# Transposes of the gated rows in parts of 128 and 384 columns, set between the halves of the next block's row transposes

**Profile.** One profiled execution on the slowest core, in us unless ns is written; L12 is line 12 of the kernel. 1 busy time (PEld: TensorE's weight loads), 2 busy tenths in 40 slices (PEclk: granted clock), 3 DMA queues, 4 the chain that ended last, 5 costly groups with the idle time before them and its releaser, 6 DMA issues. The chain is left out here.

```text
span 2293.5 us, 33701 instructions
## 1 busy us (share of the span) xinstructions
PE 2181.8 (95%) x10675; PEld 1795.7 (78%) x10676; DVE 1487.1 (65%) x2863; ACT 975.8 (43%) x1569; POOL 408.4 (18%) x564
## 2 busy tenths in 40 slices
PE   6999999999899999994889999999999999989998
PEld 5888888888688888883668888888888888867775
DVE  4787778777656666555545566686665666855564
ACT  4433334334432222222435455575555555733332
POOL 1121100110234333232110000000000000023332
PEclk9999999999899999996899999999999999999999
DMA  7111101111634333323795758697775778944431
GB/s 227 57 38 65 64 32 64 64 65 71 220 102 120 141 123 133 102 79 105 270 375 192 261 208 341 241 397 290 290 281 189 291 292 326 343 153 145 155 132 54
DMA packets 160331, 407.12 MB, mean 178 GB/s; under 512 B 18835, under 2 KB 22347, under 8 KB 160014
## 3 DMA queue, kind: packets, MB, share of 16 engines
q1 hardware_dynamic: 138518, 337.17, 41.0%
q0 software_dynamic: 14560, 43.11, 5.5%
q10 hardware_dynamic: 7200, 26.22, 2.8%
HBM read 330.12 MB, written 84.82 MB: 181 GB/s over the span
## 5 line engine op out<-in xcount | busy, mean ns | idle before, releaser
L231 PE MATMUL bank<-w_hi,mix_x 128*128 128x512 f32 x816 | 338.7, 415 | 10.0 <-DMA mix_x<-xT_dram 4.3
L233 PE MATMUL bank<-w_hi,mix_x 128*128 128x512 f32 x816 | 328.2, 402 | 0.0
L232 PE MATMUL bank<-w_lo,mix_x 128*128 128x512 f32 x816 | 328.0, 402 | 0.0
L2166 DVE TENSOR_TENSOR w_lo<-raw,w_hi 128x2048 fp32r<-128x2048 f32 x132 | 296.7, 2286 | 47.8 <-ACT w_hi L2101 47.8
L2066 PE MATMUL bank<-w_hi,x_hi 128*128 128x512 f32 x784 | 305.7, 390 | 2.1 <-DVE x_lo L2158 2.1
L2068 PE MATMUL bank<-w_hi,x_lo 128*128 128x512 f32 x784 | 305.7, 390 | 0.0
L2067 PE MATMUL bank<-w_lo,x_hi 128*128 128x512 f32 x784 | 305.5, 390 | 0.0
L2101 ACT ACTIVATE w_hi<-raw 128x2048 fp32r<-128x2048 f32 x132 | 247.6, 1929 | 25.2 <-DMA raw<-in_w 24.8
L231 PEld LDWEIGHTS bank<-w_hi,mix_x 128*128 128x128 f32 x816 | 159.3, 195 | 43.5 <-issue 5.2
L233 PEld LDWEIGHTS bank<-w_hi,mix_x 128*128 128x128 f32 x816 | 159.4, 195 | 35.5
L232 PEld LDWEIGHTS bank<-w_lo,mix_x 128*128 128x128 f32 x816 | 160.2, 196 | 31.1
(11 more groups left out here) (309 smaller groups left out, 4096.7 us busy)
## 6 DMA issues: line engine op xcount, KB each, us to landing
raw<-in_w SPq DMA_DIRECT2D x128, 1024.0 KB, 9.2
shared<-in_w SPq DMA_DIRECT2D x64, 1024.0 KB
y_dram<-y_sb ACTq DMA_DIRECT2D x50, 512.0 KB
xT_dram<-mix_x SPq DMA_DIRECT2D x34, 512.0 KB, 3.5
mix_x<-xT_dram SPq DMA_DIRECT2D x34, 512.0 KB, 4.5
shared<-in_w_in SPq DMA_DIRECT2D x24, 512.0 KB, 6.3
small<-in_x_prompt SPq DMA_DIRECT2D x16, 512.0 KB
xr_sb<-in_x_prompt SPq DMA_DIRECT2D x16, 512.0 KB
```

What stands on the lines that cost most here:

```text
L231: pe.matmul(bank[:, :], x_hi[:, k, :], wh[:, k, :], start=(k == 0), stop=False)
L232: pe.matmul(bank[:, :], x_hi[:, k, :], wl[:, k, :], start=False, stop=False)
L233: ins = pe.matmul(bank[:, :], x_lo[:, k, :], wh[:, k, :], start=False, stop=(k == KD - 1))
L2166: dve.tensor_tensor(w_lo[slot(j, m)][:, cols], raw[raw_place(e, m)][:, cols], w_hi[slot(j, m)][:, cols].bitcast(F32), ALU.subtract).then_i ...
```

**Old kernel.**

| | before |
|---|---|
| median of 3 runs | 2298.11 us (2297.84 to 2299.08) |
| the profiled execution | 2295.04 us, span 2293.5 us |
| TensorE matmul busy | 2181.8 us (95%) |
| VectorE busy | 1487.1 us (65%) |
| ScalarE busy | 975.8 us (43%) |
| GpSimd busy | 408.4 us (18%) |
| blocks of experts (activations up, L2171) | 49 |
| stretch 1090 to 2010 us: TensorE, VectorE, ScalarE busy | 890.27, 597.73, 512.38 us |
| granted TensorE clock in that stretch | 0.99 |

**Computes.**

```python
def expert_block(args):
    xb, e = args
    return (jax.nn.silu(xb @ w1_l[e]) * (xb @ w3_l[e])) @ w2_l[e]

y = lax.map(expert_block, (x_blocks, block_expert)).reshape(n_rows, D)
```

**Modification.** The eight transposes of the next block's rows are issued four and four. Behind the first four comes the transpose of the first 128 columns of hid, behind the second four the transposes of the other 384. hid itself, hidT_hi and hidT_lo are made in the same parts of 128 and 384 columns, and not 256 and 256. The products of hidT_hi with w2 go by k, both halves of the output for each k; the products of hidT_lo follow for both halves, so the first half is finished later than before. The count and the shapes of the matmuls stay.

```diff
--- before.py
+++ after.py
@@ -1927,7 +1927,9 @@
                 y_sb = eb("y_sb", [P, D])
                 T, H1, H3, AT, Y = PS[0:2], PS[2], PS[3], [PS[4], PS[7]], PS[5:7]
                 quarter = lambda bank: bank[:, :].rearrange("p (k n) -> p k n", k=4)
-                pair_of = lambda bank: quarter(bank)[:, 0:2, :]
+
+                K_OF = ((0, 1), (1, KF))
+                parts_of = lambda bank, n: quarter(bank)[:, 0:K_OF[n][1] - K_OF[n][0], :]
 
                 (entry_loaded, xe_tp, xe_hi_ready, xe_lo_ready, h1_mm, h3_mm, tanh_done, up_done, hid_ready,
                  hid_tp, hidT_hi_ready, hidT_lo_ready, y0_mm, y1_mm, y_in, y_stored, spare_filled) = [sem(n) for n in (
@@ -2051,11 +2053,12 @@
 
                     @block.tensor
                     def _(pe):
-                        def transposes(i):
+                        def transposes(i, n):
                             pe.wait_ge(rows_loaded, 16 * i + 16)
-                            for k in range(KD):
-                                ins = pe.transpose(T[k // 4][:, (k % 4) * P:(k % 4 + 1) * P], rows_in[:, k * P:(k + 1) * P], ident[:, :])
-                            ins.then_inc(xe_tp, 1)
+                            for k in range(4 * n, 4 * n + 4):
+                                ins = pe.transpose(T[n][:, (k % 4) * P:(k % 4 + 1) * P], rows_in[:, k * P:(k + 1) * P], ident[:, :])
+                            if n:
+                                ins.then_inc(xe_tp, 1)
 
                         def block_of(i, e, j, first):
                             pe.wait_ge(xe_lo_ready, 2 * i + 2)
@@ -2067,32 +2070,33 @@
                                     pe.matmul(bank[:, :], x_hi[:, k, :], wl[:, k, :], start=False, stop=False)
                                     ins = pe.matmul(bank[:, :], x_lo[:, k, :], wh[:, k, :], start=False, stop=(k == KD - 1))
                                 ins.then_inc(done, 1)
-                            transposes(i + 1)
                             for n in range(2):
+                                transposes(i + 1, n)
                                 pe.wait_ge(hid_ready, 2 * i + n + 1)
-                                for k in range(2 * n, 2 * n + 2):
-                                    ins = pe.transpose(quarter(AT[n])[:, k % 2, :], hid[:, k * P:(k + 1) * P], ident[:, :])
+                                for k in range(*K_OF[n]):
+                                    ins = pe.transpose(quarter(AT[n])[:, k - K_OF[n][0], :], hid[:, k * P:(k + 1) * P], ident[:, :])
                                 ins.then_inc(hid_tp, 1)
                             pe.wait_ge(lo_ready, 2 * parts_before(e, 2) + 2)
                             pe.wait_ge(y_in, 2 * i + 2)
                             wh, wl = w_down(w_hi, j), w_down(w_lo, j)
+                            col = lambda w, k, n: w[:, k, n * 512:(n + 1) * 512]
+                            for part, ks in enumerate(K_OF):
+                                pe.wait_ge(hidT_hi_ready, 2 * i + part + 1)
+                                for k in range(*ks):
+                                    for w in (wh, wl):
+                                        for n in range(2):
+                                            pe.matmul(Y[n][:, :], hidT_hi[:, k, :], col(w, k, n), start=(k == 0 and w is wh), stop=False)
+                            pe.wait_ge(hidT_lo_ready, 2 * i + 2)
                             for n, done in enumerate((y0_mm, y1_mm)):
-                                cols = slice(n * 512, (n + 1) * 512)
                                 for k in range(KF):
-                                    if n == 0 and k % 2 == 0:
-                                        pe.wait_ge(hidT_hi_ready, 2 * i + k // 2 + 1)
-                                    pe.matmul(Y[n][:, :], hidT_hi[:, k, :], wh[:, k, cols], start=(k == 0), stop=False)
-                                    pe.matmul(Y[n][:, :], hidT_hi[:, k, :], wl[:, k, cols], start=False, stop=False)
-                                if n == 0:
-                                    pe.wait_ge(hidT_lo_ready, 2 * i + 2)
-                                for k in range(KF):
-                                    ins = pe.matmul(Y[n][:, :], hidT_lo[:, k, :], wh[:, k, cols], start=False, stop=(k == KF - 1))
+                                    ins = pe.matmul(Y[n][:, :], hidT_lo[:, k, :], col(wh, k, n), start=False, stop=(k == KF - 1))
                                 ins.then_inc(done, 1)
 
                         pe.sem_inc(xe_tp, 1)
                         pe.sem_inc(y0_mm, 1)
                         pe.sem_inc(y1_mm, 1)
-                        transposes(0)
+                        for n in range(2):
+                            transposes(0, n)
                         all_blocks(pe, block_of, None)
 
                     @block.scalar
@@ -2127,7 +2131,7 @@
                             act.activation(tanh_h[:, :], H1[:, :], ACT.Tanh, scale=0.5).then_inc(tanh_done, 1)
                             for n in range(2):
                                 act.wait_ge(hid_tp, 2 * i + n + 1)
-                                copy(hidT_hi[:, 2 * n:2 * n + 2, :], pair_of(AT[n])).then_inc(hidT_hi_ready, 1)
+                                copy(hidT_hi[:, slice(*K_OF[n]), :], parts_of(AT[n], n)).then_inc(hidT_hi_ready, 1)
                             x_halves(i + 1)
 
                         def after(e, j, end):
@@ -2172,11 +2176,12 @@
                             dve.wait_ge(up_done, i + 1)
                             dve.wait_ge(h3_mm, i + 1)
                             for n in range(2):
-                                cols = slice(n * 256, (n + 1) * 256)
+                                cols = slice(K_OF[n][0] * P, K_OF[n][1] * P)
                                 STT(hid[:, cols], up[:, cols], 0.5, H3[:, cols], ALU.mult, ALU.mult).then_inc(hid_ready, 1)
                             for n in range(2):
                                 dve.wait_ge(hidT_hi_ready, 2 * i + n + 1)
-                                dve.tensor_tensor(hidT_lo[:, 2 * n:2 * n + 2, :], pair_of(AT[n]), hidT_hi[:, 2 * n:2 * n + 2, :].bitcast(F32),
+                                ks = slice(*K_OF[n])
+                                dve.tensor_tensor(hidT_lo[:, ks, :], parts_of(AT[n], n), hidT_hi[:, ks, :].bitcast(F32),
                                                   ALU.subtract).then_inc(hidT_lo_ready, 1)
                             x_halves(i + 1)
```

**Estimate beforehand.** First blocks were taken as bound by VectorE's loop behind ScalarE's w_hi, second blocks by TensorE. 32 x 0.35 = 11 us longer, less 17 x 0.15 = 2.5 us, net about 9 us: 2307 us, range 2299 to 2312.

**Outcome.** Run time stayed within half a per cent, up by 0.18%.

| | before | after |
|---|---|---|
| median | 2298.08 us (12 runs, 2294.75 to 2299.5) | 2301.08 us (12 runs, 2299.13 to 2303.9) |
| ratio, 95% interval | | 1.0018 (1.0010 to 1.0026) |
| the profiled execution's span | 2293.5 us | 2300.3 us |
| TensorE matmul busy | 2181.8 us | 2172.3 us |
| VectorE busy | 1487.1 us | 1487.3 us |

The kernel became slower by 3 us; the interval puts the loss between 2.3 and 6.0 us (0.10% and 0.26% of 2298 us). The work is the same; where it stands in time is not.

The account below looks back on a forecast made before the run.

Parts of the forecast that it names:

- What bounds the blocks: First blocks: VectorE's loop from w_hi through six weight splits, up and next hid, 18.43 us; second blocks follow TensorE, about 18.2 us.
- The gap that the change was to close: TensorE ahead of the products with w2: its wait of 0.30 us for hidT_hi goes.
- The delay per first block: 32 first blocks: later last transpose of hid and wider copy delay x_hi, w_hi, splits, up and next hid by 0.35 us.
- The price of the wider copy: ScalarE's copy behind hid's last transpose: its successor can start about 0.38 us after it, not 0.28.
- The gain per second block: 17 second blocks: TensorE's products start about 0.15 us earlier after hid, 2.5 us back in all.
- The sum: All 49 blocks: 11 us longer in first blocks, 2.5 us back in second ones, net about 9 us, 2307 us.
- The way to the other side: ScalarE's delay smaller or absorbed before up, TensorE sets each block: 12 us go, 2286 us; faster by over 0.2%: 0.09.

**Why the prediction was right, and which terms were mis-sized.**

The forecast was slower, 2307 us in a range from 2299 to 2312 us; 2301.08 us was measured. The direction and the mechanism held, the size did not: 9 us longer was forecast and 3 us measured (interval 2.3 to 6.0), so that the time lies near the lower end of the range. A change of over 0.2% to the slow side had been given 0.78 and one within 0.2% only 0.13; the loss came out at 0.18%, with an interval from 0.10% to 0.26%: by its median it is within 0.2%, and the interval reaches past that bound. Time is told below in intervals from the start of one hid to the next, named by the block that they end in; 45 of 48 repeat, 30 into first blocks and 15 into second ones. hid is the gated rows that TensorE transposes ahead of the products with w2.

- **What bounds the blocks.** The prediction said that in the first block of each expert VectorE's weight splits set the time, in a loop that starts when ScalarE has written w_hi, and that second blocks follow TensorE. This held, and it is the main cause of the measured outcome: the splits began 4.49 us after hid before and 4.78 us after it in the changed kernel, and the interval from hid to hid into first blocks grew from 18.42 to 18.71 us. One extra copy on ScalarE in the kernel before, which feeds nothing and puts off the copies behind it by 0.19 us, lengthened these intervals by 0.19 us and left those into second blocks alone. With half of x_hi copied in ScalarE's idle time between the two parts of hidT_hi they fell to 18.23 us, and the kernel took 2287.63 us, beside 2298.95 us of the kernel before.
- **The gap that the change was to close.** The prediction said that TensorE's wait ahead of the products with w2 goes. It went, and the products start 1.20 us after hid, not 1.48 to 1.55. But in first blocks that only makes TensorE wait elsewhere: its load for the first transpose of hid waits 1.06 us for hid, where it waited 0.20 us before. The gain counts in second blocks alone.
- **The delay per first block: 0.35 us said, 0.29 us measured.** The last transpose of hid had been put at 1.51 us after hid and ended at 1.45 (1510.85 - 1509.40). The term was mis-sized because a transpose was taken at 0.13 us, the mean of a group of eight (1.02 us of weight loads). That group starts behind a matmul of 512 columns, so its first step is 0.23 us and the other six are (1.02 - 0.14 - 0.23) / 6 = 0.108 us. In the changed kernel the seven steps from the first transpose of hid to the last were one of 0.17 and six of 0.11 us, 0.83 us and not 0.91. The price of the wider copy held: the next copy starts 0.39 us behind one of 384 columns and 0.28 behind one of 256.
- **The gain per second block: 0.15 us said, 0.25 us measured.** The same price of a transpose was behind most of it. From the load for the first transpose of hid to that for the first product are eight steps, 1.04 us at 0.13 each; they took 0.84 us (1510.58 - 1509.74). So the products came at 1.20 us after hid and not at about 1.4. An interval into a second block begins at the hid of a first block, where the products had started at 1.48 us; of the 0.28 us won there the interval kept 0.25.
- **The sum.** It was 32 x 0.35 less 17 x 0.15, 9 us. With the measured terms it is 32 x 0.29 less 17 x 0.25, 5 us; over the 45 intervals that can be compared one by one it is 4.9 us. The medians show 3 us, and their interval (2.3 to 6.0 us) holds 4.9; what makes the rest of the difference stays open.
- **The way to the other side.** The prediction named one in which ScalarE's delay is absorbed and TensorE sets each block: 2286 us. In first blocks nothing absorbed it.

Which part of the change made the loss was measured too. The new order of the products alone left both kinds of intervals as they were (18.42 and 18.18 us; ratio 1.0005, 0.9995 to 1.0014). With this order in place, the other two parts of the change were each tried with and without the other. The table has the interval into first blocks, the one into second blocks, and the time:

| | parts of 256 and 256 columns | parts of 128 and 384 columns |
|---|---|---|
| all row transposes ahead of those of hid | 18.42, 18.18 us; 2300.02 us | 18.63, 17.85 us; 2298.47 us |
| row transposes four and four, between them | 18.74, 18.18 us; 2308.54 us | 18.71, 17.93 us; 2301.08 us |

The last field is the change itself, timed in another series (kernel before 2298.08 us there, 2298.95 us for the other three). Of its 0.29 us in first blocks the parts make 0.21 and the interleaving 0.08. But the parts also give 0.33 us back in second blocks, so over the 45 intervals they cost 1.4 us, and the interleaving, which takes 0.08 us from both kinds, 3.6 us: without it the kernel was not slower (ratio 0.9997, 0.9987 to 1.0006). With even parts the interleaving costs more, 0.32 us in first blocks, 9.6 us over the intervals. The prediction put all of this into one chain and did not price the two parts apart.

Both act over ScalarE. The parts: the copy of 384 columns lets the next one start 0.39 us after it, that of 256 columns 0.28 us, and three transposes of hid, not two, stand behind the second part. The interleaving: four row transposes run after the first transposes of hid and push the last one back; with even parts its end moved from 1.25 to 1.57 us after hid (medians over first blocks), as much as these blocks grew. What the parts do with the old order of products was not run, so their gain in second blocks is shown for parts and new order together.

The order of ScalarE's copies is what turns a later hidT_hi into a later w_hi. The Trainium skill, "PSUM — Partial Sum Buffer", section "Engine vs sequencer instructions", says that the queues of ScalarE, VectorE and GpSimd are strictly first in, first out. The trace agrees: ScalarE sat idle for 0.49 us between the parts of hidT_hi while the row transposes that the first half of x_hi needs had ended, and only another place in its program brought that copy forward.

**What to carry to other kernels.**

Before closing a gap on the busiest engine, measure from one repetition of a step to the next, by kind of repetition: here 95% busy time on TensorE hid that two blocks in three were set by a chain through ScalarE to VectorE. Time the parts of a change apart and together: what one part cost here depended on the other. Splitting work into an early small part and a late wide one helps the consumer that starts on the early part and delays everything that queues behind the late one. An idle gap on an in-order engine in such a chain is the place to move independent work to: here that one move took about 13 us off the changed kernel (2301.08 and 2287.63 us), where the change had added 3.

**What the runs showed of the hardware.**

- ScalarE's copies of 128, 256, 384 and 512 columns from PSUM took 0.28, 0.38, 0.49 and 0.60 us, but the next copy started before the one ahead had ended by the profile: 0.39 us after the start for 384 columns (1511.27 - 1510.88), 0.28 us for 256 (1590.85 - 1590.57), 0.19 us for the extra one of 120. In this chain it is the distance of starts that was paid: 0.19 us of it lengthened each first block by 0.19 us, though the extra copy took 0.30 us.
- The durations rise by (0.60 - 0.28) / 384 = 0.83 ns a column. The Trainium skill, "ScalarE: Activation LUTs", section "Step-by-step: what each stage is for", states 0.833 ns per element for all 19 functions tried; the trace agrees.
- Transposes of 128x128 float32 followed one another at 0.108 us (granted clock 1.00), while the mean of a group that starts behind a matmul of 512 columns reads 0.13 us. Over the eight steps from the first transpose of hid to the first product that made 0.20 us (1.04 said, 0.84 measured).
- Products into two PSUM banks in turn, with the same stationary operand for both, took no longer here than products into one bank: 18.42 and 18.18 us from hid to hid in either order.
